# Reordering two projections and some weight splits between two transformer blocks

**Profile.** How to read it: one execution, slowest core, us unless ns; L and a number is a source line. 1 busy time by engine, 2 the same in 40 slices (tenths; PEclk the granted TensorE clock), 3 DMA queues, 4 the chain that set the end, 5 groups by cost and what they waited for, 6 DMA issues and landing times.

```text
span 726.3 us, 10001 instructions
## 1 busy us (share of the span) xinstructions
PE 705.7 (97%) x3794; PEld 568.9 (78%) x3794; DVE 515.5 (71%) x759; ACT 380.0 (52%) x549; POOL 64.6 (9%) x74
## 2 busy tenths in 40 slices
PE   4999999999999999999999999999999999999997
PEld 2887666767888877888877787789888898788886
DVE  1456898537587774785669988897799775766854
ACT  2335435645536344564447877747734448744442
POOL 0002110341020000000000000011002602300000
PEclk9999999999999999999999999999999999999999
DMA  9999688588346931666679999955544575545541
GB/s 287 349 278 384 240 305 320 203 300 337 117 145 209 367 120 59 207 206 196 180 248 336 355 365 363 374 193 163 145 119 142 148 232 172 169 152 194 161 137 59
DMA packets 104894, 164.07 MB, mean 226 GB/s; under 512 B 10896, under 2 KB 53613, under 8 KB 104718
## 3 DMA queue, kind: packets, MB, share of 16 engines
q1 hardware_dynamic: 102942, 155.54, 64.8%
q0 software_dynamic: 1904, 7.90, 3.1%
HBM read 162.33 MB, written 1.08 MB: 225 GB/s over the span
## 4 chain that ended last, share of the span: by engine, by line
PE 86%; DVE 6%; ACT 3%; DMA 2%; issue 1%; SPq 1%; POOL 0%; ACTq 0%; DVEq 0%; POOLq 0%
PE p L578 25%; PE p L580 23%; PE p L579 23%; DVE s_rawr L1886 2%; PE p L636 2%; PE p L647 2%; PE p L1253 2%; DMA s_raw<-in_w_gate_dram 2%; PE p L693 1%; PE p L1081 1%; ACT s_hi L1423 1%; PE p L705 1%; DMA s_sg<-in_b_ada_dram 1%; DVE s_PP L1997 1%; PE p L1124 1%
## 5 line engine op out<-in xcount | busy, mean ns | idle before, releaser
L1886 DVE TENSOR_TENSOR s_rawr<-s_raw,s_hi 128x1024 fp32r<-128x1024 f32 x240 | 289.5, 1234 | 48.7 <-ACT s_hi L1423 48.5
L1423 ACT ACTIVATE s_hi<-s_raw 128x1024 fp32r<-128x1024 f32 x240 | 245.3, 1055 | 123.0 <-PE p L580 64.8
L578 PE MATMUL p<-s_hi,s_Ah 128*128 128x512 f32 (+1 forms) x448 | 180.8, 404 | 2.1 <-DVE s_rawr L1886 1.8
L580 PE MATMUL p<-s_hi,s_Al 128*128 128x512 f32 (+1 forms) x448 | 173.3, 387 | 0.0
L579 PE MATMUL p<-s_rawr,s_Ah 128*128 128x512 f32 (+1 forms) x448 | 173.2, 387 | 0.0
L578 PEld LDWEIGHTS p<-s_hi,s_Ah 128*128 128x128 f32 x448 | 84.2, 188 | 31.1 <-issue 10.2
L580 PEld LDWEIGHTS p<-s_hi,s_Al 128*128 128x128 f32 x448 | 84.1, 188 | 17.8
L579 PEld LDWEIGHTS p<-s_rawr,s_Ah 128*128 128x128 f32 x448 | 84.4, 188 | 15.3 <-issue 0.5
L578 PE MATMUL p<-s_hi,s_Bh 128*128 128x512 f32 x192 | 76.3, 397 | 0.5 <-DVE s_BI L2451 0.3
L580 PE MATMUL p<-s_hi,s_Bl 128*128 128x512 f32 x192 | 75.0, 390 | 0.0
L579 PE MATMUL p<-s_rawr,s_Bh 128*128 128x512 f32 x192 | 74.8, 390 | 0.0
(11 more groups left out here) (382 smaller groups left out, 843.4 us busy)
## 6 DMA issues: line engine op xcount, KB each, us to landing
s_raw<-in_w_in_dram SPq DMA_DIRECT2D x80, 512.0 KB, 4.8
s_raw<-in_w_exp_gate_dram SPq DMA_DIRECT2D x64, 256.0 KB, 4.1
s_raw<-in_w_exp_up_dram SPq DMA_DIRECT2D x64, 256.0 KB, 4.9
s_raw<-in_w_exp_down_dram SPq DMA_DIRECT2D x32, 512.0 KB, 5.5
s_GS<-in_w_ada_dram SPq DMA_DIRECT2D x12, 1024.0 KB, 7.4
s_raw<-in_w_gate_dram SPq DMA_DIRECT2D x16, 512.0 KB, 9.6
s_GS<-in_w_ada_dram SPq DMA_DIRECT2D x8, 512.0 KB, 8.8
s_raw<-in_w_ret_out_dram SPq DMA_DIRECT2D x8, 512.0 KB, 3.5
```

Of the source, the lines that this page charges most:

```text
L578: pe.matmul(o, xh, wh, start=start, stop=False)
L580: return pe.matmul(o, xl, wh, start=False, stop=stop)
L1423: act.activation(T.hi[:, i % NHL, :], T.raw[:, i % NRAW, :], ACT.Copy).then_inc(*S.hi(i))
L1886: dve.tensor_tensor(T.lo[:, i % NRAW, :], T.raw[:, i % NRAW, :], T.hi[:, i % NHL, :].bitcast(F32), ALU.subtract).then_inc(*S.lo_dve(i))
```

**Old kernel.**

| What | Value |
|---|---|
| median of three runs | 728.6 us (727.63 to 728.93) |
| the profiled execution | 727.63 us, span 726.3 us |
| TensorE (PE) busy | 705.7 us, 97% of the span |
| VectorE (DVE) busy | 515.5 us, 71% |
| ScalarE (ACT) busy | 380.0 us, 52% |
| GpSimd (POOL) busy | 64.6 us, 9% |
| PE's share of the chain that ended last | 86% |
| all high parts, L1423 | 240 of 1055 ns |
| all low parts, L1886 | 240 of 1234 ns |
| mean DMA rate | 226 GB/s |

**Reference program.**

```python
xn = rmsnorm_2(h, norm_gain[i]).astype(dt)
proj = xn @ w_in[i]
aq, ak, av, ag, bq, bf, bi, bg, gate_a, gate_b = jnp.split(proj, split_pts, axis=-1)
...
ya = moba_attention(qa, ka, va, rel_bias).transpose(0, 2, 1, 3).reshape(b, s, MOBA_WIDTH)
ya = (ya * jax.nn.silu(ag.astype(f32))).astype(dt) @ w_up_a[i]
...
kb = (1.0 - lb) * jax.nn.sigmoid(-fpre)          # fpre is bf
qb = jax.nn.silu(bq.astype(f32)).reshape(b, s, HGRN_HEADS, HGRN_KDIM)
yb = hgrn2_chunkwise(qb, kb, vb, log_f)
...
merged = jax.nn.sigmoid(gate_a.astype(f32)) * ya.astype(f32) + jax.nn.sigmoid(gate_b.astype(f32)) * yb.astype(f32)
h = h + merged.astype(dt) @ w_out[i]
```

**Patch.** The order of the pieces becomes bq, bf, each whole, in place of bq's first half, bf, bq's second half, and the banks of the projections change sides. The transposes of the input's columns, the sums that make its second half, and ScalarE's and VectorE's work on bq and bf follow the new order; the first scan levels stand one piece earlier. Three more places move: the splits of `dn15` go ahead of the last SiLU and the last hidden product; av's last piece goes behind the transposes of both aq and ak; and ScalarE's first exponentials go ahead of the high parts of sa0's third and fourth piece, a lag of two splits that the later `his(6)` takes back.

```diff
@@ the list of pieces, the banks, the levels
-    some("bq", (0, 1)), some("bf", range(4)), some("bq", (2, 3))
-    for name in SECOND[2:]:
+    for name in SECOND:
         some(name, range(4))
...
-LEVEL_AFTER = [1, 2, 4, 5, 6, 7, 9, 10, 11]
+LEVEL_AFTER = [0, 1, 3, 4, 6, 7, 9, 10, 11]
@@ TensorE
-    rows_back(0, 1), rows_back(1, 1)
-    t_free[0] = t_free[1] = S.dve_moe.at("lo", 15)
-    u3_cols(0)
-    rows_back(2, 1)
-    u3_cols(2)
+    rows_back(0, 1), rows_back(1, 1), rows_back(2, 1)
...
-    uses("bq", 0, 2, A, u3, turned=True)
-    uses("bf", 0, 1, A, u3, turned=True)
-    u3_cols(4), u3_cols(6)
-    uses("bf", 1, 4, A, u3, turned=True)
+    u3_cols(0), u3_cols(2)
+    uses("bq", 0, 1, A, u3, turned=True)
+    u3_cols(4)
+    uses("bq", 1, 2, A, u3, turned=True)
+    u3_cols(6)
+    uses("bq", 2, 4, A, u3, turned=True)
...
+    uses("bf", 0, 2, A, u3, turned=True)
...
-    uses("bq", 2, 4, A, u3, turned=True)
+    uses("bf", 2, 4, A, u3, turned=True)
...
-            q.wait_ge(*S.act_hgrn.at("bq", 1))
+            q.wait_ge(*S.act_hgrn.at("bf", 1))
...
-        if name == "aq":
-            uses("av", 3, 4, A, u3)
+    uses("av", 3, 4, A, u3)
@@ ScalarE
-        his_to(AT[f"up{n + 2}", 2] if n < 14 else AT["dn15", 0])
+        his_to(AT[f"up{n + 2}", 2] if n < 14 else AT["dn15", 1] + 1)
     silu(15)
-    his_to(AT["dn15", 1] + 1)
     hid_high(15)
...
+    heads("bq", "bq", T.T1, T.T1, ACT.Silu, 1.0)
+    his(2)
     heads("f", "bf", T.T2, T.fA, ACT.Sigmoid, 1.0)
     q.wait_ge(*S.act_hgrn.at("f", 1))
     heads("bf", "bf", T.T2, T.T2, ACT.Sigmoid, -1.0)
-    his(2)
-    heads("bq", "bq", T.T1, T.T1, ACT.Silu, 1.0)
...
     cols_scaled("yb", 0, T.Bh, T.g_hg, 4), cols_scaled("yb", 2, T.Bh, T.g_hg, 4)
-    his_to(AT["sa1", 0])
     exps(S.act_moba, S.dve_moba, 0)
...
     gate_second("sb1")
-    his(4)
+    his(6)
@@ VectorE
-        lows_to(AT[f"up{n + 2}", 2] if n < 14 else AT["dn15", 0])
+        lows_to(AT[f"up{n + 2}", 2] if n < 14 else AT["dn15", 1] + 1)
...
     hidden(15)
-    lows_to(AT["dn15", 1] + 1)
     hid_low(15)
...
+    gated(1, 0)
     cols_scaled("u3", 0, T.Ah, T.Al, T.g_in2)
+    residual(1, 0)
+    gated(1, 1), residual(1, 1)
+    cols_scaled("u3", 2, T.Ah, T.Al, T.g_in2)
+    lows_to(AT["bq", 3])
+    cols_scaled("u3", 4, T.Ah, T.Al, T.g_in2)
+    lows_to(AT["bf", 0])
+    cols_scaled("u3", 6, T.Ah, T.Al, T.g_in2)
     gated(0, 0), gated(0, 1)
-    cols_scaled("u3", 2, T.Ah, T.Al, T.g_in2)
-    gated(1, 0), residual(1, 0)
-    lows_to(AT["bf", 1])
-    gated(1, 1), residual(1, 1)
+    residual(0, 0), residual(0, 1)
     lows_to(AT["bf", 2])
-    cols_scaled("u3", 4, T.Ah, T.Al, T.g_in2)
-    cols_scaled("u3", 6, T.Ah, T.Al, T.g_in2)
-    lows_to(AT["bf", 3])
-    residual(0, 0), residual(0, 1)
-    lows_to(AT["bq", 2])
...
-    normed("bf", T.T2)
-    lows_to(AT["bi", 1])
     normed("bq", T.T1)
     lows_to(AT["bi", 2])
+    normed("bf", T.T2)
...
-    lows_to(AT["bi", 0] + LEVEL_AFTER[0] + 4)
+    lows_to(AT["bi", 0] + 4)
```

More of the change, by code:

```diff
@@ L108 @@
 PAIR = {name: (i + 1) % 2 for i, name in enumerate(CHUNKS)}
-PAIR["bq"], PAIR["bf"] = 0, 1
-PAIR.update({name: (i + 1) % 2 for i, name in enumerate(SECOND[2:] + ["ub0", "ua0", "ub1", "ua1", "wu0", "wu1", "pg0", "pg1"])})
-LEVEL_AFTER = [1, 2, 4, 5, 6, 7, 9, 10, 11]
+PAIR.update({name: i % 2 for i, name in enumerate(SECOND + ["ub0", "ua0", "ub1", "ua1", "wu0", "wu1", "pg0", "pg1"])})
+LEVEL_AFTER = [0, 1, 3, 4, 6, 7, 9, 10, 11]
 ADA_COL = {6: 2, 7: 2, 8: 3, 9: 3}
@@ L1192, in pe_program @@
         down(n, 1, (0, 1), (f"dn{n}", 1, 1))
-    def u3_cols(k0):
-        q.wait_ge(*S.dve_moe.at("x3", min(k0 // 2, 2), 1))
-        turn(lambda tt, k: T.X3[:, tt, 128 * k:128 * k + 128], ("u3", k0), S.dve_cols.at("u3", k0))
     hidden_cols(15)
@@ L1213, in pe_program, with u3_cols @@
     z_free[2] = z_free[3] = [S.dve_moe.at("gy", 0, 1)]
+    t_free[0] = t_free[1] = S.dve_moe.at("lo", 15)
+    def u3_cols(k0):
+        q.wait_ge(*S.dve_moe.at("x3", min(k0 // 2, 2), 1))
+        turn(lambda tt, k: T.X3[:, tt, 128 * k:128 * k + 128], ("u3", k0), S.dve_cols.at("u3", k0))
     def u3(h):
         return "u3", 2 * h
-    uses("bq", 0, 2, A, u3, turned=True)
-    uses("bf", 0, 1, A, u3, turned=True)
-    u3_cols(4), u3_cols(6)
-    uses("bf", 1, 4, A, u3, turned=True)
-    chunk_freed("bf", S.dve_hgrn.at("bf", 0), S.dve_hgrn.at("bf", 1))
+    u3_cols(0), u3_cols(2)
[4 more added lines that the diff above has]
+    uses("bq", 2, 4, A, u3, turned=True)
+    chunk_freed("bq", S.dve_hgrn.at("bq", 0), S.dve_hgrn.at("bq", 1))
+    uses("bf", 0, 2, A, u3, turned=True)
     b = turn_bank("norm")
@@ L1230, in pe_program @@
     t_free[b] = S.dve_moe.at("norm row")
-    uses("bq", 2, 4, A, u3, turned=True)
-    chunk_freed("bq", S.dve_hgrn.at("bq", 0), S.dve_hgrn.at("bq", 1))
+    uses("bf", 2, 4, A, u3, turned=True)
+    chunk_freed("bf", S.dve_hgrn.at("bf", 0), S.dve_hgrn.at("bf", 1))
     def level(lv):
@@ L1284, in pe_program @@
     hgrn_out(1)
-    uses("av", 0, 3, A, u3)
+    uses("av", 0, 2, A, u3)
+    uses("av", 2, 3, A, u3)
     for name, z in (("aq", T.ZC[0]), ("ak", T.ZC[1])):
@@ L1396, in pe_program @@
     for tt in range(2):
-        bank = PZ[2 * PAIR["pg1"] + tt]
-        for w in z_free[2 * PAIR["pg1"] + tt]:
+        bank = PZ[2 + tt]
+        for w in z_free[2 + tt]:
             q.wait_ge(*w)
@@ L1739, in act_program @@
             third_high()
-        his_to(AT[f"up{n + 2}", 2] if n < 14 else AT["dn15", 0])
+        his_to(AT[f"up{n + 2}", 2] if n < 14 else AT["dn15", 1] + 1)
     silu(15)
-    his_to(AT["dn15", 1] + 1)
     hid_high(15)
-    his_to(AT["bf", 0])
+    his_to(AT["bq", 2])
     rows_out(2, 0), rows_out(2, 1)
@@ L1752, in act_program @@
     cols_scaled("u3", 0, T.Ah, T.g_in2), cols_scaled("u3", 2, T.Ah, T.g_in2)
-    his_to(AT["bf", 2])
-    cols_scaled("u3", 4, T.Ah, T.g_in2), cols_scaled("u3", 6, T.Ah, T.g_in2)
+    his(1)
+    cols_scaled("u3", 4, T.Ah, T.g_in2)
+    his(1)
+    cols_scaled("u3", 6, T.Ah, T.g_in2)
     his(1)
@@ L2501, in dve_program @@
     hidden(15)
-    lows_to(AT["dn15", 1] + 1)
     hid_low(15)
-    lows_to(AT["bf", 0])
+    lows_to(AT["bq", 2])
     rows_out(2, 0), rows_out(2, 1)
@@ L2555, in dve_program @@
                              op0=ALU.mult, op1=ALU.add).then_inc(*S.dve_moe("norm2"))
-    lows_to(AT["bq", 3])
+    lows_to(AT["bf", 3])
     def normed(name, dst):
@@ L2586, in queries @@
             q.wait_ge(*S.dve_hgrn.at("A", lv - 1))
-        if lv == 1:
-            q.wait_ge(*S.act_hgrn.at("bq", 1))
         dve.tensor_tensor(T.qks[lv % 2][0].rearrange("p h (n b) -> p (h n) b", b=B), blocks(T.T1, B, 1), blocks(T.fA, B, 1), ALU.mult).then_inc(*S.dve_hgrn("q", lv))
```

**Predicted.** TensorE was taken to bound the kernel, with no arithmetic added or removed. The terms 0.5 + 0.4 - 1.0 + 0.5 + 1.8 + 2.0 = 4.2 us slower gave a forecast of 732.6 us, range 729.6 to 735.6.

**Effect.** Change in run time: +0.53%.

The kernel after takes 731.46 us (median of six runs, 730.94 to 731.83) beside 728.24 us for the kernel before (median of six runs): 3.2 us slower. Over all 24 executions of the kernel after, whose mean is 732.1 us, the ratio is 1.0053, with a 95% interval of 1.004 to 1.0065.

A forecast was written before the change was run, and what follows sets the result against it.

The forecast's parts named there:

- main cause: At the second exponentials, sb0's second piece has no high part until they are over: about 2.0 us more waiting.
- The rival case: Splits and reciprocals still come in time behind both exponentials, only the earlier scan counts: 728.2 us; chance of the same, 0.08.
- The first exponentials: Behind them, low parts and gate products delay the reciprocals, then GpSimd's scalings; the first softmax's transposes end some 1.8 us later.
- The last hidden product: At the hand-over to the second block, two splits before the last SiLU lose about 0.5 us ahead of the hidden transposes.
- The seam: At the block hand-over, about 0.4 us lost around the first columns, some 1.0 us won by the new bq, bf order.
- Av's last piece behind both transposes: With av's last piece behind both transposes, about 0.5 us is lost on the transposes' banks.

**Why the prediction was right.**

The forecast was 732.6 us, slower, within 729.6 to 735.6. Measured were 731.46 us against 728.24. Direction, range and main cause held. Of the six terms of its sum, one stood for a cost that did not arise, and the other five were too small, so that the total is in part luck. The sum also names no base: 4.2 us on the 728.6 us then known gives 732.8 and not 732.6. The rival case, that all else comes in time and only the earlier scan counts, was put at 728.2 us, though the 1.0 us to be won there would leave 727.6.

**The main cause** is that ScalarE's high parts run two pieces late from the first exponentials on, so that sb0's second and third piece have none until the second exponentials are over (about 631 us). TensorE waits 1.82 us for sb0's second low part, and the transposes of the second softmax come 2.26 us later, of 3.2 in all. The forecast said 2.0. With this lag alone put into the kernel before, the same wait of 1.82 us appeared and the time was 730.66 against 727.81 us, though in the traced execution of that kernel a spell of lower clock added 1.6 us to the wait's cost. With the lag taken out of the kernel after, the wait was gone and the time was 729.35 us; with two more high parts made just ahead of the second exponentials, while the first lag stayed, it was 729.32 us. The cost belongs to the one place where a long ScalarE task stands ahead of a split that TensorE needs soon.

**The first exponentials: the step that failed.** The forecast held that the reciprocals of the softmax sums, late by 3.5 us, and then two GpSimd scalings of 3.89 us would delay the first softmax's transposes by 1.8 us. They cost nothing: from the transposes of yb to those transposes it takes 14.87 us before and 14.88 after. Relative to the start of the transposes of yb, the reciprocals came 2.6 us later (607.57 less the shift of 1.34, beside 603.64), and the scalings took 2.04 us in place of 3.89. They ended at 609.89, 0.3 us before TensorE had finished sa0's third piece (610.20). With 3.89 us they would have ended at 611.74, and the transposes would have waited about 1.5 us by this estimate: it was the duration that failed.

In the kernel before, VectorE subtracted two low parts beside the scalings, in 3.15 us where two take 2.35 elsewhere; after, it waited 1.54 us for a high part and left GpSimd alone for most of the 2.04 us. The three kernels measured with the lag at the first exponentials show 2.04 us, and the three without it 3.88 or 3.89. In the traces the duration goes with what VectorE does beside the scalings; that this is its cause was not shown by a run that changed nothing else.

The Trainium skill (SBUF — State Buffer, section "SBUF: two separate sides") says that VectorE and GpSimd share a pair of ports as an exclusive lock that is held for a whole instruction, and that a VectorE operation with two inputs in SBUF, as this subtraction, takes it against a GpSimd operation that reads SBUF. The trace agrees in direction, 3.89 us with VectorE subtracting beside and 2.04 mostly without; no run isolated the lock.

**The last hidden product** was put at 0.5 us and cost 0.95. Two more high parts stand ahead of the last SiLU and two more low parts ahead of the product on VectorE. TensorE waits 0.74 us for it by the profile, and 1.13 us lie between the starts on either side of the wait, where 0.23 is usual. The mechanism is the one forecast; its size was too small.

**The seam** was put at 0.4 us lost on the columns less 1.0 won by the new order, -0.6; it gave -0.83. Both terms were too small, and the errors nearly cancel. The first columns now make TensorE wait 1.11 us (0.35 before), and with the smaller waits beside it those around the columns grew by 1.32 us in place of 0.4. The three waits for low parts there, 0.56, 0.26 and 1.06 us, are gone, 1.88 us in place of 1.0. These waits make 0.56 of the 0.83 us; for the rest the trace names no wait. With the seam's order alone this stage was 0.84 us shorter, and the whole took 727.49 against 727.81 us, a difference that the interval does not separate from none.

**Av's last piece behind both transposes** was put at 0.5 us and cost 0.85. The second transposes wait 0.50 us for the bank that VectorE frees, as forecast. They start 1.54 us after the first ones (584.20 and 582.66), where the next instruction followed such a group after 0.79 us in the kernel before, so that 0.75 of the 0.85 us lie at this wait.

The costs of the last hidden product and of av's piece are read from starts in the traces; with both put back together the kernel after without the lag became 1.86 us faster (729.35 to 727.49), but neither was changed alone.

The terms were 4.2 us in sum and came to 3.24. The 1.8 us that did not arise were partly made up by three costs that were too small by 0.45, 0.35 and 0.26 us, with 0.23 the other way at the seam.

**What to carry to other kernels.**

In an engine that runs its tasks in program order, look at what a long task stands ahead of: a lag of two splits was free at the first exponentials and cost 2.26 us at the second, because there the next weight piece had no high part left in stock. Look also at the idle time ahead of the long task: ScalarE had waited 7.88 us for the input of those exponentials, and with the two high parts made in that time, ahead of them, the wait of 1.82 us was gone. And a duration read where another engine works beside is not sure to remain when one of the two comes later: the two scalings took 3.89 us beside VectorE's subtractions and 2.04 us mostly alone.

**What the runs showed that was not expected.**

In the profiled execution of the kernel before with only the lag of two splits put in, TensorE waited 1.82 us, started again, and was then granted its lower level of 1.2 GHz for about 3 us. Busy times in stretches of that kernel (us of the stretch; busy us with counts of TensorE, its weight loads, VectorE, ScalarE and GpSimd; granted clock as a share of full, DMA share, GB/s):

```profile
628.00:632.00 4.00, 2.18 (x10) 1.51 (x9) 1.77 (x2) 3.98 (x9) 0.00 (x0) 1.00 0.67 191
632.00:636.00 4.00, 4.00 (x13) 3.08 (x12) 2.00 (x4) 3.99 (x6) 3.22 (x3) 0.57 0.21 77
636.00:640.00 4.00, 4.00 (x23) 3.41 (x22) 4.00 (x3) 0.77 (x2) 2.80 (x2) 1.00 0.38 135
```

And of the kernel after, which waited until 633.31:

```profile
632.00:636.00 4.00, 2.69 (x12) 2.19 (x13) 2.47 (x3) 3.97 (x5) 1.42 (x2) 1.00 0.42 138
```

With the lag alone the mean granted clock was 0.57 of full from 632 to 636 us, and from the first to the second softmax's transposes it took 1.6 us longer than in the kernel after (30.33 beside 28.73), where the same wait of 1.82 us left the clock at 1.00. The matmuls of 512 columns started every 0.43 us in that spell and every 0.227 us outside it. The Trainium skill (TensorE: Matmul & The Clock Gate, section "Wait — 56ns, not 53.3ns?") gives 426.7 and 215.7 ns from start to start at 512 columns for the two levels; the trace agrees at the lower level, and its 227 ns at the full level are 5% more.

Such a wait seems to have a second price in some executions. Of 24 executions of the kernel after, six had a mean clock of 0.996 to 0.998 and took 733.3 to 733.9 us, the others 730.9 to 732.6; of six with the lag alone, three had 0.997 or 0.998. None of 29 of the kernel before was below 0.999, and none of the 33 of the three other kernels without this wait. That the lowered clock lay at this wait was traced in one execution only.
